# Five stages of a Hyena and RWKV-7 step joined as one program, with early first loads and 24 unread identity products

## The edit

The four Blocks' ends inside the chain go: each of the five stages only records its programs (class `Programs`), and one Block at the end runs all five one after the other on each engine. What a Block's end guaranteed is now waited for step by step, on the counters of the stage before. In detail:

- VectorE forms the first filter weights of the convolutions (`first_weights`) before the last convolution of `hyena_in`.
- In the last channel block of the convolutions, GpSimd takes two of the four groups of products (`final_products`) and the two operations for the context tokens; VectorE keeps the rest. TensorE does the half of the inverse products that needs only the first half of the spectrum (`out_half` with `kt` 0) for all four channel groups before it waits for the second half. Ahead of that it runs 24 products of the identity that nothing reads.
- `middle` loads its first six weight pieces and the rows 8 to 11 of `y_d` during the convolutions, and takes the rows in another order. Its work buffers are laid out anew.
- `rwkv_scan` loads its first rows as soon as each is stored, into memory that the stage before no longer uses.
- `last_proj` loads its first weights and rows during the scan (`ahead`), and TensorE does its first two products of 16 (`chunk` 0 and 1) between the last steps of the scan.

The diff, cut (GpSimd's, ScalarE's and VectorE's lists at the end are like the two shown):

```diff
+class Programs:
+    def __enter__(self):
+        return self
+
+    def __exit__(self, *_):
+        return False
+
+    def sync(self, program):
+        self.of_sync = program
+
...
+                wait(pe_, "done", PAIRS - 1)
+                L.first_weights(v)
                 for n in range(3):
                     conv(2, KE - 1, n)
                 gated(KE - 1)
                 gate(KE - 1)
+        return block, pe_, ac_, dv_, s_o
...
+        in_pe, in_act, in_dve, in_stored = hyin[1:]
+        with Programs() as block:
             @block.sync
             def _(sp):
                 wait = waiter(sp)
+                for n in range(3):
+                    sp.wait_ge(in_stored[n], 16 * KE)
...
                     po.dma_start(A["y_d"][at:at + P, :], yout[ch % 2][:, :]).then_inc(s_y[ch % 2], 16)
-                walk({"J*": store})
+
+                def final_products(b, o, kt):
+                    if (b, o, kt) == final:
+                        for m in range(3):
+                            wait(pe_, "I", b, m, 0 if m == 2 else 1)
+                        for n in ("H", "X"):
+                            wait(dv_, "sum", n, b, o, kt)
+                            wait(ac_, "took", n, b, o, 4)
+                        own, across = slice(2, 5), ((2, 3), (3, 2), (4, 4))
+                        for n, (a, a_s) in enumerate(across):
+                            po_.did(nc.gpsimd.tensor_tensor(X[0][:, 1, n, :], X[1][:, 1, a_s, :], H[1][:, 0, a, :], MUL), ("sr",))
+                        po_.did(nc.gpsimd.tensor_tensor(X[0][:, 0, 0:3, :], X[1][:, 0, own, :], H[1][:, 0, own, :], MUL), ("rr",))
+
+                def final_prompt(b, o, kt):
+                    if (b, o, kt) == final:
+                        wait(dv_, "multiplied", b, o, kt)
+                        wait(po_, "rr")
+                        po_.did(nc.gpsimd.tensor_tensor(H[1][:, 1, 4, :], X[0][:, 1, 2, :], Y[:, 0, 2, :], ADD))
+                        po_.did(nc.gpsimd.tensor_tensor(H[1][:, 0, 4, :], X[0][:, 0, 2, :], Y[:, 1, 2, :], SUB), ("prompt",))
+                walk({"J*": store, "mul": final_products, "comb": final_prompt})
...
-                def out(b, c):
-                    for kt in range(2):
-                        wait(dv_, "U", b, 1, kt)
-                    wait(dv_, "prompt", b, 1)
-                    q = free("J", b, c)
+                def out_half(q, c, kt):
                     ch = slice(c * P, (c + 1) * P)
                     for m in range(2):
-                        for kt in range(2):
-                            for cs in range(2):
-                                mm(q[:, 0, m * 256:(m + 1) * 256], X[1][:, cs, 2 * kt + m, ch], inv[:, 2 * cs + m, kt, :], kt + cs == 0, kt + cs == 2)
+                        for cs in range(2):
+                            mm(q[:, m, 0:256], X[1][:, cs, 2 * kt + m, ch], inv[:, 2 * cs + m, kt, :], kt + cs == 0, kt + cs == 2)
+
+                def out(b, c):
+                    if (b, c) == (NB - 1, 1):
+                        q = free("J", b, c)
+                        for n in range(24):
+                            mm(q[:, 0, 0:256], G["tab"][:, 0:P], dft[:, 0:256])
+                    wait(dv_, "U", b, 1, 0)
+                    if b < NB - 1:
+                        q = free("J", b, c)
+                        out_half(q, c, 0)
+                    elif c == 1:
+                        for cc in (1, 0, 2, 3):
+                            out_half(free("J", b, cc), cc, 0)
+                    q = pair[ring["J", b, c][0]]
+                    wait(dv_, "U", b, 1, 1)
+                    out_half(q, c, 1)
+                    if b < NB - 1:
+                        wait(dv_, "prompt", b, 1)
+                    else:
+                        wait(po_, "prompt")
+                    ch = slice(c * P, (c + 1) * P)
                     for cs in range(2):
-                        last = mm(q[:, 1, 0:P], H[1][:, cs, 4, ch], invp[:, cs, :], cs == 0, cs == 1)
+                        last = mm(q[:, 1, 256:256 + P], H[1][:, cs, 4, ch], invp[:, cs, :], cs == 0, cs == 1)
                     pe_.did(last, ("J", b, c))
+                for n in ("C12", "C21"):
+                    pe.wait_ge(in_dve.sem, in_dve.now((n, 2 * KE - 1)))
+                pe.wait_ge(in_act.sem, in_act.now(("turned", 0, KE - 1)))
...
+            def first_weights(v_):
+                v_.wait_ge(s_l["tab"], 16)
+                v_.wait_ge(s_l["w4"], 32)
+                dv_.did(stt(wsd[0][:, :], w4[:, 2, :], sign, w4[:, 0, :], MUL, ADD), ("w", 0, 0))
+            L.first_weights = first_weights
...
+                    if (b, o, kt) == final:
+                        Xr, Xs, Hs = X[o][:, 0, :, :], X[o][:, 1, :, :], H[o][:, 1, :, :]
+                        wait(dv_, "sum", "X", b, o, kt)
+                        wait(dv_, "U", b, o, 0)
+                        for t, a, a_s in ((0, 2, 3), (1, 3, 2), (2, 4, 4)):
+                            dv_.did(tt(Y[:, 0, t, :], Xr[:, a, :], Hs[:, a_s, :], MUL), ("rs", b, o, kt))
+                        dv_.did(tt(Y[:, 1, 0:3, :], Xs[:, at, :], Hs[:, at, :], MUL), ("multiplied", b, o, kt))
+                        return
...
+                    if (b, o, kt) == final:
+                        Z = X[0]
+                        wait(po_, "rr")
+                        wait(dv_, "rs", b, o, kt)
+                        dv_.did(tt(Z[:, 1, 0:2, :], Z[:, 1, 0:2, :], Y[:, 0, 0:2, :], ADD), ("ys", b, o, kt))
+                        wait(dv_, "multiplied", b, o, kt)
+                        for t in range(2):
+                            dv_.did(tt(Z[:, 0, t, :], Z[:, 0, t, :], Y[:, 1, 1 - t, :], SUB), ("yr", b, o, kt))
+                        wait(dv_, "yr", b, o, kt)
+                        dv_.did(tt(X[o][:, :, 2, :], Z[:, :, 0, :], Z[:, :, 1, :], ADD))
+                        dv_.did(tt(X[o][:, :, 3, :], Z[:, :, 0, :], Z[:, :, 1, :], SUB), ("U", b, o, kt))
+                        return
...
-        Y_PARTS = [slice(0, 1), slice(1, 4), slice(4, 8), slice(8, 12), slice(12, KE)]
+        Y_PARTS = [slice(8, 12), slice(0, 4), slice(4, 8), slice(12, KE)]
+        KS = [k for ks in Y_PARTS for k in range(ks.start, ks.stop)]
...
-                load_w(0)
+                for part in range(5):
+                    sp.wait_ge(conv_pe.sem, conv_pe.now(("H", NB - 1, 1, part)))
+                for k in range(RING):
+                    load_w(k)
+                for m in range(3):
+                    sp.wait_ge(conv_dve.sem, conv_dve.now(("took", "I", NB - 1, m)))
+                for part in range(5):
+                    sp.wait_ge(conv_pe.sem, conv_pe.now(("X", NB - 1, 1, part)))
+                for n in range(2):
+                    sp.wait_ge(conv_stored[n], 32 * (NB - 1))
                 load_y(0)
-                for k in range(1, RING):
-                    load_w(k)
-                    if k < len(Y_PARTS):
-                        load_y(k)
+                for c in range(4):
+                    sp.wait_ge(conv_pe.sem, conv_pe.now(("J", NB - 1, c)))
+                load_y(1)
+                load_y(2)
+                for n in range(2):
+                    sp.wait_ge(conv_stored[n], 32 * NB)
+                load_y(3)
...
+                for c in range(4):
+                    pe.wait_ge(conv_dve.sem, conv_dve.now(("took", "J", NB - 1, c)))
+                for n, k in enumerate(KS):
                     if k in [ks.start for ks in Y_PARTS]:
                         pe.wait_ge(s_y[[ks.start for ks in Y_PARTS].index(k)], 16)
-                    pe.wait_ge(s_w[k % RING], 16 * (k // RING + 1))
+                    pe.wait_ge(s_w[n % RING], 16 * (n // RING + 1))
                     for j in range(NT):
-                        last = mm(ps[:, j, :], y[:, k, j * P:(j + 1) * P], w[:, k % RING, :], k == 0, k == KE - 1)
-                    pe_.did(last, ("k", k))
+                        last = mm(ps[:, j, :], y[:, k, j * P:(j + 1) * P], w[:, n % RING, :], n == 0, n == KE - 1)
+                    pe_.did(last, ("k", n))
...
-        Y_PARTS = [slice(0, 1), slice(1, 4), slice(4, 8), slice(8, 12), slice(12, KE)]
+        Y_PARTS = [slice(0, 4), slice(4, 8), slice(8, 14), slice(14, KE)]
...
+            def ahead(sp):
+                y_v = A["y_d"].rearrange("(k p) t -> p k t", p=P)
+                for k in range(RING):
+                    sp.dma_start(w[:, k, :], w_dram[0, k * P:(k + 1) * P, first]).then_inc(s_w[k], 16)
+                sp.wait_ge(scan_y, 6 * 16 * (KE - 2))
+                for n in range(3):
+                    sp.dma_start(y[:, Y_PARTS[n], :], y_v[:, Y_PARTS[n], :]).then_inc(s_y[n], 16)
+            block.ahead = ahead
+
+            def chunk(pe, k):
+                if k == 0:
+                    pe.wait_ge(scan_act.sem, scan_act.now(("took", "O", KE - 1)))
+                if k in [ks.start for ks in Y_PARTS]:
+                    pe.wait_ge(s_y[[ks.start for ks in Y_PARTS].index(k)], 16)
```

(174 more changed lines are left out.)

42 lines of the change are left out of this document (24 added, 18 removed).

## The program it belongs to

```python
def _long_conv(u, spec, bias):
    L = u.shape[1]
    n = 2 * L
    U = jnp.fft.rfft(u, n=n, axis=1)
    y = jnp.fft.irfft(U * spec[None], n=n, axis=1)[:, :L]
    return y + u * bias

def _hyena_mixer(h, P, j):
    ...
    proj = h @ P["hy_w_in"][j] + P["hy_b_in"][j]
    vx, zg = proj[..., : 3 * E], proj[..., 3 * E:]
    vx = _short_conv(vx, P["hy_conv_w"][j], P["hy_conv_b"][j])
    v, x1, x2 = jnp.split(vx, 3, axis=-1)
    ...
    y = v.astype(f32)
    for o, gate in enumerate((x1, x2)):
        y = gate.astype(f32) * _long_conv(y, spec[:, o], fft_bias[o])
    y = y.astype(h.dtype) * jax.nn.silu(zg)
    return y @ P["hy_w_out"][j] + P["hy_b_out"][j]

def _rwkv_mixer(h, h_shift, s0_f, s0_b, P, j):
    ...
    o_f, s_f = _wkv7_scan(r_h, decay_h[0], k_dir[0], v_h, -kk, kk * iclr_h[0], s0_f, False)
    o_b, s_b = _wkv7_scan(r_h, decay_h[1], k_dir[1], v_h, -kk, kk * iclr_h[1], s0_b, True)
    o = o_f + o_b
    ...
    out = (o.astype(h.dtype) * jax.nn.silu(zg)) @ P["rw_w_o"][j]
    return out, s_f, s_b

...
        x = x + gate * _rms_norm(out, P["norm_post"][i])
```

## The kernel as it stood

| what | value |
|---|---|
| median time of 3 runs | 2682.8 us (2681.88 to 2683.63) |
| the profiled execution's own time | 2687.12 us |
| its span in the trace | 2685.3 us |
| TensorE matmul (PE) busy | 2465.2 us, 92% |
| TensorE weight load (PEld) busy | 1653.7 us, 62% |
| VectorE (DVE) busy | 1660.4 us, 62% |
| ScalarE (ACT) busy | 716.0 us, 27% |
| GpSimd (POOL) busy | 516.9 us, 19% |
| mean granted TensorE clock | 0.963 of full |

### Its profile

The page is one execution under the profiler, slowest core; times in us unless marked ns, Lnnn a source line. Parts: engine busy times, 40 slices in busy tenths (PEclk is TensorE's granted clock), DMA queues, the critical chain, the costliest instruction groups (busy, mean ns, idle before and its releaser), DMA issues. The chain is left out here.

```text
span 2685.3 us, 61111 instructions
## 1 busy us (share of the span) xinstructions
PE 2465.2 (92%) x26938; PEld 1653.7 (62%) x26938; DVE 1660.4 (62%) x2533; ACT 716.0 (27%) x1314; POOL 516.9 (19%) x630
## 2 busy tenths in 40 slices
PE   6999999989999958999999999489999999998699
PEld 2777777743544533346777777267878777777443
DVE  5556555559989960235454544479888989886102
ACT  3100101112122110221000001366666666663000
POOL 2444444310000000100000000113233323231000
PEclk8999999989999989999999999689999999999699
DMA  6233333522213108532333332211212121110441
GB/s 219 83 92 103 107 92 93 169 95 78 79 49 95 52 20 287 189 91 68 126 104 121 109 110 94 69 27 29 55 33 53 39 52 41 48 44 21 142 180 55
DMA packets 237950, 242.41 MB, mean 90 GB/s; under 512 B 80072, under 2 KB 195096, under 8 KB 236533
## 3 DMA queue, kind: packets, MB, share of 16 engines
q1 hardware_dynamic: 225490, 195.00, 24.1%
q0 software_dynamic: 11552, 43.27, 4.2%
q10 hardware_dynamic: 644, 0.24, 0.0%
HBM read 184.95 MB, written 53.49 MB: 89 GB/s over the span
## 5 line engine op out<-in xcount | busy, mean ns | idle before, releaser
L105 PE MATMUL ps<-hT_sum,hS 128*128 128x320 f32 x768 | 217.1, 432 | 0.0
L105 PEld LDWEIGHTS ps<-hT_sum,hS 128*128 128x128 f32 x768 | 143.5, 190 | 55.9
L105 PE MATMUL ps<-m_w,m_y 128*128 128x320 f32 (+1 forms) x496 | 166.2, 490 | 0.0
L105 PE MATMUL ps<-hT,hw 128*128 128x320 f32 x512 | 151.0, 439 | 8.9 <-DVE hT L113 8.9
L105 PE MATMUL ps<-f_w,f_y 128*128 128x512 f32 x320 | 141.0, 603 | 13.8 <-DMA f_y<-scratch_y_d 13.0
L1251 POOL DMA_DIRECT2D scratch_rkvz_d<-m_w x64 | 34.7, 543 | 557.3 <-DVE m_w L116 438.1
L2100 POOL TENSOR_TENSOR e_Sd<-e_S,e_pcd 128x128 f32<-128x128 f32 x112 | 58.7, 524 | 420.2 <-ACT e_S L119 168.1
L105 PEld LDWEIGHTS ps<-m_w,m_y 128*128 128x128 f32 x496 | 94.3, 192 | 63.9 <-issue 36.4
L105 PEld LDWEIGHTS ps<-hT,hw 128*128 128x128 f32 x512 | 98.9, 193 | 50.5 <-issue 11.0
L105 PEld LDWEIGHTS ps<-f_w,f_y 128*128 128x128 f32 x320 | 61.6, 193 | 92.8 <-issue 77.7
L462 POOL TENSOR_TENSOR hS<-hw 128x512 f32<-128x512 f32 x64 | 82.2, 1284 | 183.0 <-PE ps L105 182.9
(11 more groups left out here) (326 smaller groups left out, 5639.3 us busy)
## 6 DMA issues: line engine op xcount, KB each, us to landing
hw<-in_hy_w_in SPq DMA_DIRECT2D x64, 512.0 KB, 5.5
scratch_rkvz_d<-m_w POOLq DMA_DIRECT2D x64, 320.0 KB, 2.8
m_room<-in_ada_w SPq DMA_DIRECT2D x24, 512.0 KB, 6.4
scratch_vx_d<-hot POOLq DMA_DIRECT2D x32, 320.0 KB, 5.5
conv_room<-scratch_vx_d SPq DMA_DIRECT2D x8, 1280.0 KB, 9.4
aw<-in_ada_w SPq DMA_DIRECT2D x8, 1024.0 KB, 18.4
f_w<-in_rw_w_o SPq DMA_DIRECT2D x32, 256.0 KB, 4.0
m_x<-in_rw_w_k SPq DMA_DIRECT2D x6, 1024.0 KB, 6.0
```

The lines of the kernel that those rows point to most:

```text
L105: return nc.tensor.matmul(out, lhsT, rhs, start=first, stop=last)
```

## Measured

The kernel now needs 2.3% less time.

The changed kernel takes 2623.1 us (median of 4 runs, 2620.28 to 2624.63) against 2683.2 us: a ratio of 0.9772 with a 95% interval from 0.9755 to 0.9789, or 60.1 us. The profiled execution after took 2620.28 us with a span of 2618.5 us.

What follows compares the result with a forecast made beforehand. The prediction took TensorE, busy for 92% of the span, to bound the kernel, with gains only where it stands still. Its terms, 8 + 12 + 1 + 5 + 15 + 16 = 57 us, gave 2626 us, range 2610 to 2648 us.

Steps and rivals of the forecast that it cites:

- The main cause: At the stage borders: TensorE's waits, 76 us in all, lie on the path that sets the end.
- The first filter weights: Start of the convolutions: forming these weights early takes about 8 of TensorE's 10.0 us wait.
- The scan's first step: Start of the scan: only ScalarE's last step of middle stays in the way; 15 of 19.4 us go.
- The last projection: Its 13.0 us wait goes and two products fill idle places of the scan's end: 16 us.
- Middle's first rows: Start of middle: TensorE's wait for rows falls from 10.4 to about 2 us, 8 us.
- The 3 us that were given back: Start of middle: transfers already move 340 GB/s, so 3 us return to a later wait on rows.
- 4 us off VectorE's chain: Convolutions' end: with GpSimd beside VectorE, 4 of the 23.2 us wait for the spectrum go.
- its account of how the kernel could become slower: Early loads queue, transfers starve TensorE, GpSimd lengthens VectorE's chain: about 2692 us; chance of slower 0.02.
- The identity products' 1 us: Convolutions' end: 24 products hide in the wait for the spectrum and keep the clock up, about 1 us.
- the halves: Convolutions' end: half of the inverse products, 17.4 us behind the spectrum wait, move into it: about 8 us.

## Looking back

### Why the prediction held, and where its sum was wrong

**The main cause was named rightly.** Predicted were 2626 us, measured 2623.1 us, 60.1 us below the kernel before. The main cause is that at the borders of the stages TensorE no longer waits for a stage's first loads, which before could start only when the last store of the stage ahead had landed and its Block had ended. With the joined program kept and only these loads moved back behind the last store at three borders, and with them the last projection's first two products behind the scan, the kernel took 2668.9 us: 45.7 of the 60.1 us were gone again, and TensorE's waits were back at 12.5, 13.4 and 19.1 us (10.4, 19.4 and 13.0 us in the kernel before). Some 3 us of the 12.5 and 6 us of the 19.1 come from that experiment's own larger first piece of rows and order of loads, so about 37 of the 60.1 us are shown to hang on the early loads and the two early products. The border ahead of the convolutions, where the first filter weights are formed early, was not tried alone; its share is read from the traces.

**Joining as such is worth less.** With the loads late but no Block's end, the scan's first wait was 13.4 and not 19.4 us. The Block's end cost 6 us there (8.8 us from the last store's issue to the next stage's first load, 2.7 us without it), 1.8 us at the convolutions' end (4.3 against 2.5 us) and 0.4 us at the last projection (5.8 against 5.4 us). Why it differs so much from border to border was not tried.

**The terms at the borders were sized well.** These are differences of two profiled executions, which lie 66.8 us apart where the medians differ by 60.1. The first filter weights: 8 us predicted, 9.0 measured, plus 2.9 us for the products behind the wait, which ran at a granted clock of 0.50 (1.2 GHz) in the 4 us after it before (573 to 577 us) and at 1.00 after. The scan's first step: 15 us predicted, 15.5 measured (19.45 to 3.96 us). The last projection: 16 us predicted, 18.1 measured. Middle's first rows: 8 us predicted, 7.7 measured (10.36 to 2.65 us). The 3 us that were given back for crowded transfers at middle's start never fell due: its first 80 products took 72.0 us before and 70.6 us after.

**The step that failed: GpSimd was counted as help at the convolutions' end.** The prediction took 4 us off VectorE's chain there, because GpSimd does two of four groups of products. The second half of the spectrum came 3.7 us later instead (26.9 us against 23.2 us after the last forward product). Beside GpSimd's product of 1536 columns, which took 4.40 us, a VectorE product of 512 columns took 3.80 us and ended 0.55 us after GpSimd's; with GpSimd standing still the next ones took 0.68 us. Operations of 1024 columns took 2.23 instead of 1.22 us, and GpSimd's own of 512 columns 2.0 to 2.24 us against 1.28 us elsewhere. So within the accuracy of GpSimd's rows the two engines worked in turn: VectorE was spared 4.7 us of work and lost 8.3 us to waiting inside its operations, and its chain grew from 24.6 to 28.4 us. With all products back on VectorE, and the rest of the change kept, the chain took 24.6 us as before, the convolutions' end was 2.7 us shorter, and the kernel took 2619.6 us against 2623.1. The Trainium skill, in "SBUF — State Buffer", section "Who interferes with whom", says that a VectorE instruction with two inputs from SBUF contends with a GpSimd instruction that reads SBUF, and that one blocks the other rather than sharing with it. By that rule the two lists of products could not overlap, as both read two SBUF operands, and this trace agrees with 3.80 against 0.68 us and 2.23 against 1.22 us. The prediction's forecast looked at GpSimd's speed alone; that GpSimd lengthens VectorE's chain stood only in its account of how the kernel could become slower.

**The identity products' 1 us is not shown.** The prediction gave it for a clock kept up through the wait for the first half of the spectrum. They do not keep it up to the work they serve: they end 3.0 us early, and behind the gap the granted clock over 4 us is 0.57, against 0.50 in the run without them. The first inverse products are 0.7 us shorter with them, and the wait behind these is longer by as much. To middle's first product it took 41.0 us without them and 40.2 us with them, and a second run that has them was 0.6 us longer than the changed kernel in the same place, so at most 0.8 us is theirs; the time without them was 2621.4 us. They lie wholly inside the wait, so they cost TensorE nothing there.

**The convolutions' end was sized at twice what it gave.** The convolutions' end as a whole brought 10.8 us where the terms for it (4 + 8 for the chain and the halves, 1 for the identity products, 8 for middle's rows) made 21. The chain is the difference: 4 us were forecast and 3.7 us lost, while the products behind the wait for the second half gave 6.9 us (17.5 to 10.6) and middle's wait 7.7.

**What the prediction missed, and what made up for it.** The early half of the inverse products was counted only in the last channel block. The same lines change the order in blocks 0 to 2, and there the middle of the convolutions became 9.2 us shorter. With the old wait alone put back in these blocks the stretch of 308.5 us became 317.8 us (317.7 us before) and the kernel took 2632.5 us. Each of three waits of 1.91 us fell to 0.19 us, 5.2 us in all. Behind such a wait sixteen instructions took 5.41 us in two of three blocks before and 3.9 us after, another 3 us; in the first block the granted clock was 0.60 before (688 to 692 us) and 1.00 after (674 to 677 us). Some 0.7 us more have nothing to do with the wait: the stretch's first sixteen instructions took 7.1 us in the changed kernel's profile, and 8.8 us before and in all four experiments. So the sum came out near by luck, because two errors cancelled: 10 us too much at the convolutions' end, and 12 us (9.2 and 2.9) that were not in it.

**What did not move.** The scan from its first product to its last centering product took 793.9 us before and 794.0 us after, and the end from the last projection's second half 83.1 us in both: no cost of the new memory places and early loads shows there. The scan's equality to 0.1 us is partly chance, as with the same products it took from 788.0 to 794.7 us in the experiments.

### What to carry to other kernels

At a border between stages, read from TensorE's wait list what the first instruction behind it waited for, and count the whole chain back to the last store: most of that chain goes when loads of other data are issued earlier, and work of the next stage can fill the idle places at the stage's end. Before work is moved to GpSimd to relieve VectorE, look whether the two would run at the same time on operands in SBUF; here VectorE lost 8.3 us and was spared 4.7. A filler that is to hold the clock has to reach up to the work it serves: with a gap of 3.0 us behind it the first inverse products took 8.9 us, without a gap 7.2 us, and even that was worth little as another wait followed. Where a half of the real work is ready early, that half is the better filler: in channel blocks 0 to 2 it was worth 8.6 us, the identity products at most 0.8.

### What the hardware showed that was not expected

- A wait of 1.91 us cost another 1.5 us behind it: sixteen instructions at 5.41 instead of 3.9 us, though not in every block; in one of three before, and in one of three with the old wait put back, it was 3.72 us.
- VectorE's and GpSimd's operations on two operands in SBUF ran in turn: a VectorE operation of 0.68 us took 3.80 us beside a GpSimd one of 4.40 us.
- The startup's duration differs between executions of the same instructions: the input projection's first product began at 58.4 us in the profile before, at 58.3 us in the changed kernel's and at 60.3 to 61.8 us in those of the four experiments. The scan differs as well: 788.0 us in one profile and 793.0 to 794.7 us in the other five; what sets the one apart stays open. Differences of 3 and 6 us between two spans can lie there, so stretches between landmarks were compared, not spans.
